# Scores by head over 64 partitions, output weights split early, expert rows turned earlier: one transformer layer, fp32, one core

### What is the reference?

```python
for l in range(DEPTH):                       # one layer, 2048 tokens, 1024 columns
    h = rms_norm(x, norm_mix_w[l]) * (1.0 + sc_mix) + sh_mix
    x = x + g_mix * hybrid_mixer(h, ...)
    h = rms_norm(x, norm_ffn_w[l]) * (1.0 + sc_ffn) + sh_ffn
    x = x + g_ffn * hierarchical_moe(h, ...) # 32 experts, 2 of them for each token
return rms_norm(x, final_norm_w)

def hybrid_mixer(h, ...):
    x_lru, y_lru, q, f_fwd, f_bwd, v_in, g = jnp.split(h @ w_in, cuts, axis=-1)
    lru = rms_norm((rg_lru(xc) + rg_lru(xc, reverse)) * gelu(y_lru), norm_lru_w)
    hg = hgrn2(q, v, f_fwd) + hgrn2(q, v, f_bwd, reverse)     # 8 heads of 64
    hg = rms_norm(hg, norm_hgrn_w) * silu(g)
    return jnp.concatenate([lru, hg], axis=-1) @ w_out

def hgrn2_chunk(state, qc, kc, vc, lf):      # the part that the chunk stage computes, in both directions
    b = jnp.cumsum(lf, axis=2)
    inter = jnp.einsum('bhtd,bhde->bhte', qc * jnp.exp(b), state)
    decay = jnp.exp(jnp.where(incl, b[:, :, :, None, :] - b[:, :, None, :, :], -jnp.inf))
    scores = jnp.einsum('bhtd,bhsd,bhtsd->bhts', qc, kc, decay)
    return inter + jnp.einsum('bhts,bhse->bhte', scores, vc)
```

### What does the change do?

Three parts. In the chunks the queries lose their zero halves: every raise works on tiles of 512 columns, not 1024, and each score product over 128 partitions and 128 columns becomes two over 64 partitions and 64 columns, one for each head, whose results go to different PSUM banks. The output weights are scaled and split as eight more pieces in the stage of the recurrence's inputs, stored, and loaded once the products of the projection are done, into the buffers that these leave; the clearing of 16 MB of `ybuf`, which was in that earlier stage, is issued by the chunks' DMA queue instead. In the experts the rows of the next window are turned halfway through the gate and up products, into a second pair of `x_hi` and `x_lo`, and ScalarE and VectorE prepare them ahead of the activation.

```diff
@@ mix_lru_inputs @@
-        PIECES_OF = [range(8 + (5 * gi) // 2, 8 + (5 * gi + 5) // 2) for gi in range(8)]
+        PIECES_OF = [range(8 + (7 * gi) // 2, 8 + (7 * gi + 7) // 2) for gi in range(8)]
...
+                if p >= 28:
+                    pool.dma_start(raw[p % 2][:].rearrange("p h n -> p (h n)"), t["w_out"][0, (p - 28) * P:(p - 27) * P, :]).then_inc(
+                        raw_in[p % 2], 16)
+                    return
...
+                if p >= 28:
+                    pool.wait_ge(lo_done, p + 1)
+                    pool.dma_start(t["wo2"][p - 28], w3[p % 2][:].bitcast(F32)).then_inc(w3_out[p % 2], 16)
...
-                    pool.dma_start(t["ybuf"][(SURE + u) * P:(SURE + u + 1) * P, :].rearrange("p (h n) -> p h n", h=2),
-                                   zeros[:].unsqueeze(1).to_broadcast([P, 2, BANK])).then_inc(zero_out, 16)
...
-            pool.wait_ge(zero_out, 16 * 32)
...
+                if p >= 28:
+                    k = p - 28
+                    at = (V_NORM_LRU + k) if k < CT else (V_NORM_HG + k - CT)
+                    dve.wait_ge(raw_in[p % 2], 16 * (p // 2) + 16)
+                    dve.scalar_tensor_tensor(out=raw[p % 2][:], in0=raw[p % 2][:], scalar=g["cols"][:, at:at + 1],
+                                             in1=g["gates"][:, 0, :].rearrange("p (h n) -> p h n", h=2),
+                                             op0=ALU.mult, op1=ALU.mult).then_inc(scaled, 1)
...
@@ mix_chunks @@
-        BY_HEAD = [P, 2, CT, P]
-        first = [sb(f"{n}_first", BY_HEAD if n[0] == "q" else W) for n in ("qf", "kf", "qb", "kb")]
-        mid = [[sb(f"{n}_mid{i}", BY_HEAD if n[0] == "q" else W) for i in range(2)] for n in ("qf", "kf", "qb", "kb")]
+        first = [sb(f"{n}_first", W) for n in ("qf", "kf", "qb", "kb")]
+        mid = [[sb(f"{n}_mid{i}", W) for i in range(2)] for n in ("qf", "kf", "qb", "kb")]
...
+                    for u in range(2 * n, 2 * n + 2):
+                        q.dma_start(t["ybuf"][(SURE + u) * P:(SURE + u + 1) * P, :].rearrange("p (h n) -> p h n", h=2),
+                                    zeros[:].unsqueeze(1).to_broadcast([P, 2, BANK])).then_inc(zero_out, 16)
+                    if n == FILLED:
+                        q.wait_ge(f_mm, UNITS)
+                        for k in range(KD):
+                            dst = hs[:, 2 * k:2 * k + 2, :, :] if k < CT else f_w[k - CT][:].rearrange(
+                                "p k a n -> p (k a n)").rearrange("p (h a n) -> p h a n", h=2, a=2)
+                            q.dma_start(dst.bitcast(F32), t["wo2"][k]).then_inc(g["wo_in"][k], 16)
...
-                        for half, at in enumerate(HALVES):
-                            last = dve.tensor_tensor(first[x][at, half, :, :], inp["q"][r][at, :, :], inp[gate][r][at, :, :],
-                                                     ALU.mult)
+                        last = dve.tensor_tensor(first[x][:], inp["q"][r][:], inp[gate][r][:], ALU.mult)
...
-                            dve.tensor_tensor(both_heads(QF, l + 1, 1 << l)[:, :, :, 1, :], both_heads(QF, l, 1 << l)[:, :, :, 1, :],
-                                              twice(pf[:, :, 0], 1 << l), ALU.mult)
...
+                        dve.tensor_tensor(half_of(QF, l + 1, l, 1), half_of(QF, l, l, 1), bcast_inner(pf[:, :, 0], 1 << l), ALU.mult)
+                        dve.tensor_tensor(half_of(QB, l + 1, l, 0), half_of(QB, l, l, 0), bcast_inner(pb[:, :, 1], 1 << l),
+                                          ALU.mult).then_inc(up_v, 1)
...
-                        out = bank[2 * ((l + 1) % 2) + j // 2][:, (j % 2) * 2 * P:(j % 2 + 1) * 2 * P]
                         for keys, queries, w in ((KF, QF, 1), (KB, QB, 0)):
-                            mm = pe.matmul(out.rearrange("p (h n two a) -> p h n two a", h=2, two=2, a=1 << l)[:, :, :, w, :],
-                                           arr(keys, l)[:, j, :],
-                                           arr(queries, l)[:, :, j, :].rearrange("p h (n two a) -> p h n two a", two=2,
-                                                                                 a=1 << l)[:, :, :, w, :],
-                                           start=True, stop=True)
+                            for half, at in enumerate(HALVES):
+                                out = bank[2 * ((l + 1) % 2) + half][:, j * P:(j + 1) * P]
+                                mm = pe.matmul(halves(out.unsqueeze(1), l)[:, :, w, :], arr(keys, l)[at, j, :],
+                                               halves(arr(queries, l)[at, j:j + 1, :], l)[:, :, w, :], start=True, stop=True)
...
@@ phase_output @@
-            for k, done in ((slice(0, CT), wo_in), (slice(CT, KD), wo_in2)):
-                q.dma_start(wo[:, k, :], t["w_out"][0].rearrange("(k p) n -> p k n", p=P)[:, k, :]).then_inc(done, 16)
...
-            for k in range(KD):
-                act.wait_ge(wo_done, k + 1)
-                nc.scalar.activation(wo_hi[:, k, :], wo[:, k, :], ACT.Copy).then_inc(wo_hi_done, 1)
...
-                dve.scalar_tensor_tensor(out=wo[:, k, :], in0=wo[:, k, :], scalar=g["cols"][:, at:at + 1],
-                                               in1=g["gates"][:, 0, :], op0=ALU.mult, op1=ALU.mult).then_inc(wo_done, 1)
-            for k in range(KD):
-                dve.wait_ge(wo_hi_done, k + 1)
-                dve.tensor_tensor(wo_lo[:, k, :], wo[:, k, :], wo_hi[:, k, :].bitcast(F32), ALU.subtract).then_inc(wo_split, 1)
...
-                        pe.wait_ge(wo_split, k + 1)
+                        pe.wait_ge(g["wo_in"][k], 16)
...
@@ phase_experts @@
-        x_hi = sb("e_x_hi", [P, KD, P], F32R)
-        x_lo = sb("e_x_lo", [P, KD, P], F32R)
+        x_hi = [sb(f"e_x_hi{r}", [P, KD, P], F32R) for r in range(2)]
+        x_lo = [sb(f"e_x_lo{r}", [P, KD, P], F32R) for r in range(2)]
...
                 split(w + 1, range(EARLY))
+                turned(w + 1, 1 - r)
                 dve.wait_ge(sg_done, w + 1)
                 dve.wait_ge(at_mm, w)
                 dve.tensor_tensor(prod[:], up_ps[:], sg[:], ALU.mult).then_inc(prod_done, 1)
-                turned(w + 1)
                 split(w + 1, range(EARLY, GU))
...
                     mm.then_inc(w_used[p], 1)
-                turn(w + 1, 1 - r, i + r)
+                    if p == EARLY - 1:
+                        turn(w + 1, 1 - r, i + r)
```

More of the change, by code:

```diff
@@ L345, in persistent2, with persistent3 @@
     g["token"] = sb("token", [P, TOK_TILES], I32)
+def persistent3(nc, ctx, g):
+    sb = lambda n, s, d=F32: ctx.enter_context(nc.sbuf_tensor(n, s, d))
     g["window"] = sb("window", [1, 4, WINDOWS + 3], I32)
@@ L391, in phase_mix @@
     mix_sem = own.enter_context(semaphores(nc))
+    g["hs"] = own.enter_context(nc.sbuf_tensor("h_slice", [P, KD, 2, BANK], F32R))
     with ExitStack() as ctx:
@@ L401, in phase_mix @@
             mix_scans(nc, t, g)
-        mix_chunks(nc, t, g)
+    g["fill_w"] = [own.enter_context(nc.sbuf_tensor(f"fill_w{i}", [P, KD, 2, P], F32R)) for i in range(4)]
+    g["wo_in"] = [mix_sem(f"wo_in{k}") for k in range(KD)]
+    mix_chunks(nc, t, g)
 def mix_lru_inputs(nc, t, g):
@@ L428, in mix_lru_inputs @@
         hi_done, lo_done, mm_done, evac, h_used = (sem(n) for n in ("w_hi_done", "w_lo_done", "xy_mm", "xy_evac", "xy_h_used"))
-        zero_set, zero_out, ea, lb_exp, chain = (sem(n) for n in ("zero_set", "zero_out", "softplus_exp", "lb_exp", "xy_chain"))
+        ea, lb_exp, chain, scaled = (sem(n) for n in ("softplus_exp", "lb_exp", "xy_chain", "wo_scaled"))
         block = ctx.enter_context(nc.Block())
@@ L459, in _ @@
                 weights(p)
-            pool.memset(zeros[:], 0.0).then_inc(zero_set, 1)
-            pool.wait_ge(zero_set, 1)
             for gi in range(8):
@@ L476, in _ @@
                     part_out(p - 2)
-            part_out(26)
-            part_out(27)
-            pool.wait_ge(zero_out, 16 * 32)
+            part_out(34)
+            part_out(35)
             for i in range(3):
@@ L482, in _ @@
             for i in range(2):
-                pool.wait_ge(w3_out[i], 16 * 6)
+                pool.wait_ge(w3_out[i], 16 * 10)
         @block.scalar
@@ L488, in high @@
                 act.wait_ge(raw_in[p % 2], 16 * (p // 2) + 16)
+                if p >= 28:
+                    act.wait_ge(scaled, p - 27)
                 if p >= 18:
@@ L544, in _ @@
             dve.tensor_scalar(lbt[:, 3, :], lbt[:, 2, :], -1.0, 1.0, ALU.mult, ALU.add)
-            for p in range(8, 28):
+            for p in range(8, 36):
                 low(p)
@@ L1075, in mix_chunks @@
         hs, h_in, lbt = g["hs"], g["h_in"], g["lbt"]
-        f_w = [sb(f"fill_w{i}", [P, KD, 2, P], F32R) for i in range(3)]
+        f_w = g["fill_w"]
+        zeros = sb("zeros", [P, BANK])
+        zero_set, zero_out = sem("zero_set"), sem("zero_out")
         f_stage = [sb(f"fill_stage{i}", [P, BANK]) for i in range(3)]
@@ L1151, in whole, with half_of @@
             return x.rearrange("p j (n two) -> p (j n) two", two=2)
```

(52 more changed lines are left out.)

21 lines of the change are left out of this document (4 added, 17 removed).

### Where does the old version spend its time?

How to read it: one execution, slowest core, us unless ns; L and a number is a source line. 1 busy time by engine, 2 the same in 40 slices (tenths; PEclk the granted TensorE clock), 3 DMA queues, 4 the chain that set the end, 5 groups by cost and what they waited for, 6 DMA issues and landing times. The chain is left out here.

```text
span 2835.9 us, 38892 instructions
## 1 busy us (share of the span) xinstructions
PE 2344.2 (83%) x11447; PEld 1891.9 (67%) x11448; DVE 1582.7 (56%) x1911; ACT 1204.2 (42%) x1650; POOL 1165.1 (41%) x1104
## 2 busy tenths in 40 slices
PE   6789949989699999987399960999999999999930
PEld 2358836667588888876388850777878777777720
DVE  1221136665287787888622233575565577676739
ACT  1422236654144444444211111555555556465624
POOL 1533321111165555566322215345343546345535
PEclk9889979999899999988699975999999999999965
DMA  8959933345744546521333315576585777877738
GB/s 300 353 213 347 365 145 137 140 149 205 245 149 151 185 143 214 164 64 45 99 119 134 132 60 156 181 271 255 211 291 220 274 274 282 305 267 257 294 142 354
DMA packets 313981, 587.95 MB, mean 207 GB/s; under 512 B 21632, under 2 KB 144632, under 8 KB 310411
## 3 DMA queue, kind: packets, MB, share of 16 engines
q1 hardware_dynamic: 267354, 415.51, 42.6%
q0 software_dynamic: 37296, 137.46, 12.9%
q10 hardware_dynamic: 9216, 33.56, 2.9%
HBM read 447.99 MB, written 138.46 MB: 207 GB/s over the span
## 5 line engine op out<-in xcount | busy, mean ns | idle before, releaser
L2186 DVE TENSOR_TENSOR e_w_lo<-e_raw,e_w_hi 128x2048 fp32r<-128x2048 f32 x128 | 375.8, 2973 | 117.3 <-ACT e_w_hi L2125 108.7
L2125 ACT ACTIVATE e_w_hi<-e_raw 128x2048 fp32r<-128x2048 f32 x192 | 357.2, 1908 | 150.1 <-issue 86.6
L2093 POOL TENSOR_TENSOR e_w_lo<-e_raw,e_w_hi 128x2048 fp32r<-128x2048 f32 x64 | 329.5, 5169 | 141.8 <-ACT e_w_hi L2125 134.4
L1587 PE MATMUL fill_ps<-h_slice,fill_w 128*128 128x512 f32 x864 | 224.9, 408 | 0.0
L2271 PE MATMUL e_gate_ps<-e_w_hi,e_x_hi 128*128 128x512 f32 x384 | 160.9, 419 | 40.8 <-DVE e_x_lo L2203 39.6
L1587 PEld LDWEIGHTS fill_ps<-h_slice,fill_w 128*128 128x128 f32 x864 | 160.7, 194 | 30.4
L1521 PE MATMUL h_bank<-qf_mid,kf_mid 128*128 128x128 f32 x768 | 153.5, 282 | 22.8 <-DVE score L1410 19.3
L1311 POOL TENSOR_TENSOR kf_mid<-kf_mid,pf 128x256 f32<-128x256 f32 x80 | 84.3, 1053 | 196.4 <-PE h_bank L1521 167.5
L2271 PE MATMUL e_up_ps<-e_w_hi,e_x_hi 128*128 128x512 f32 x384 | 157.5, 410 | 0.0
L2271 PE MATMUL e_up_ps<-e_w_lo,e_x_hi 128*128 128x512 f32 x384 | 156.0, 406 | 0.0
L2271 PE MATMUL e_up_ps<-e_w_hi,e_x_lo 128*128 128x512 f32 x384 | 155.7, 406 | 0.0
(11 more groups left out here) (375 smaller groups left out, 5541.7 us busy)
## 6 DMA issues: line engine op xcount, KB each, us to landing
e_raw<-in_expert_w_gate SPq DMA_DIRECT2D x128, 512.0 KB, 6.6
e_raw<-in_expert_w_up SPq DMA_DIRECT2D x128, 512.0 KB, 8.0
e_raw<-in_expert_w_down SPq DMA_DIRECT2D x64, 1024.0 KB, 6.5
h_slice<-hh SPq DMA_DIRECT2D x80, 512.0 KB, 6.1
fill_w<-w SPq DMA_DIRECT2D x36, 1024.0 KB, 5.8
ada<-in_ada_w SPq DMA_DIRECT2D x12, 2048.0 KB, 13.7
ybuf<-e_y ACTq DMA_DIRECT2D x48, 512.0 KB, 6.7
hh<-h_st POOLq DMA_DIRECT2D x32, 512.0 KB, 6.6
```

The costliest lines, as they stand in the source:

```text
L1587: mm = pe.matmul(fill_ps[u % 2][:], f_w[u % 3][:, k, a, :], hs[:, k, b, :], start=(k == 0 and term == 0), stop=(k == KD - 1 and term == 2))
L2093: pool.tensor_tensor(w_lo[p][:], raw[p][:], w_hi[p][:].bitcast(F32), ALU.subtract).then_inc(lo_done[p], 1)
L2125: nc.scalar.activation(w_hi[p][:], raw[p][:], ACT.Copy).then_inc(hi_done[p], 1)
L2186: dve.tensor_tensor(w_lo[p][:], raw[p][:], w_hi[p][:].bitcast(F32), ALU.subtract).then_inc(lo_done[p], 1)
```

### How long did it take before?

| | before |
|---|---|
| median of 3 runs | 2839.21 us (2838.91 to 2843.13) |
| the profiled execution | 2837.49 us, span 2835.9 us |
| TensorE matmul busy | 2344.2 us (83%) |
| VectorE busy | 1582.7 us (56%) |
| ScalarE busy | 1204.2 us (42%) |
| GpSimd busy | 1165.1 us (41%) |
| DMA | 587.95 MB, mean 207 GB/s |

### What was predicted before the run?

Chunks with projection products were taken as TensorE-bound, those without and the 36 us behind the last chunk as VectorE-bound. Savings of 20 + 12 + 18 + 25 = 75 us gave 2764 us, range 2715 to 2860.

### Faster or slower?

About level: a run takes 0.16% more time than it did.

| | before | after |
|---|---|---|
| median of 19 runs each | 2838.8 us (2831.35 to 2846.96) | 2843.5 us (2835.33 to 2846.91) |
| ratio to before | | 1.0016, 95% interval 1.0009 to 1.0024 |
| the profiled execution's span | 2835.9 us | 2841.9 us |

The change leaves the kernel's time almost as it was, 0.16% longer. The forecast was 75 us less.

The account below looks back on a forecast made before the run.

Parts of the forecast that it names:

- four gains: Whole kernel: 20 us unfilled chunks, 12 us filled chunks, 18 us output weights, 25 us experts, together 75 us less.
- The gain of the output weights: Start of output stage: of 36 us, about 18 us for first tile's load and split remain; 18 us go.
- the other 57 us: The gains outside the output weights: 20 us unfilled chunks, 12 us filled chunks, 25 us experts.
- the chunks' 32 us: Chunk stage: 20 us less in four chunks without projection products, 12 us less in twelve with them.
- the experts' 25 us: Experts: TensorE waits 39.6 us for split rows; turning them half a window earlier should remove 25 us.
- taken as even: Recurrence inputs: clearing that leaves and eight output-weight pieces that come were taken to cancel, no time change.
- forecast 12 us less: Twelve chunks with projection products: 1 us less each, as TensorE is idle under 2 us there.
- The way to a slower kernel: Scores: two heads' weight loads run serially, 1.8 us more a level, 151 us over 84; about 2947 us; one in five.
- TensorE's time of a level stays: Scores: records double from 16 to 32, but with heads side by side a level stays at about 1.9 us.
- forecast 20 us less: Four chunks without projection products, bound by VectorE (27.28 of 31 us busy): 5 us less each.
- 7 us each as forecast: Chunks: halved query products and lighter first and last levels take 7 us of VectorE work off each chunk.
- The VectorE bound: Chunks without projection products: VectorE, busy 27.28 of 31 us, was taken to set their length.

### Why was the prediction wrong?

**The main cause.** The forecast was 75 us less, made of four gains and no price. The gain of the output weights came and was larger than said (28.3 us in place of 18), and the stage of the recurrence's inputs, put at no change, took 25.2 us more and ate nearly all of it. Of the other 57 us that were forecast nothing arrived in sum: the chunks' 32 us turned into a loss of 11 us, as TensorE pays for each change between half-height and full-height products and as its clock sank, and the experts' 25 us into a gain of 6 us, as one wait took another's place. With 4 us more between output tile and experts, whose cause is open, the sum is 6 us more in the traces, and 0.16% (0.09 to 0.24%) by 19 runs each.

**The recurrence's inputs, "taken as even": the step that failed first.** The prediction set the clearing that leaves this stage against the eight pieces that come. But the clearing was hardly on the path: without clearing and without the eight pieces TensorE still waited 25.6 us at the stage's end, against 26.6 us with the clearing. The pieces were on it: with them it waits 46.7 us, and leaving them out, all else equal, let the scans begin 20.7 us earlier. A piece goes through one of two buffers: load, scale, copy, subtract, store. The timeline after, at the stage's end, ScalarE's and GpSimd's lines:

```profile
376.31 0.60 ACT L516 ACTIVATE xy_stage<-p_bank 128x512 f32<-128x512 f32 x1 [8.18 <-DMA projT<-xy_stage]
...
380.39 1.06 ACT L500 ACTIVATE w_part<-w_raw 128x1024 fp32r<-128x1024 f32 x1 [2.54 <-issue]
...
386.73 1.06 ACT L500 ACTIVATE w_part<-w_raw 128x1024 fp32r<-128x1024 f32 x1 [5.28 <-DMA wo<-w_part]
...
392.04 1.06 ACT L500 ACTIVATE w_part<-w_raw 128x1024 fp32r<-128x1024 f32 x1 [4.25 <-DMA wo<-w_part]
...
394.64 0.53 POOL L464 DMA_DIRECT2D wo<-w_part  x1 [4.78 <-DMA wo<-w_part]
```

The last pieces come every 5 to 6 us, each held back by the store of the one before last in its buffer, though TensorE had started its last product of the stage at 360.2 us. Ahead of them ScalarE waits 8.18 us for a store of the stage's own results, which GpSimd issues from 369.27 us, behind a piece's load and another's store. The stage's length was TensorE's 181 us plus this tail; the busy time of engines that were mostly idle (VectorE 3.59 us of the 40 from 300 to 340 us before) did not show it. The other 5 us are TensorE's own: in this stage its 768 records take 181.2 us from the first to the last in place of 176.6 (345 records in 80 us against 354). The kernel before with nothing but its tiles moved showed the same slower pace, so it comes with the addresses, at a granted clock of 1.00 in all cases. The prediction had no term for that.

**The chunks with projection products, forecast 12 us less, 11 us more.** The way to a slower kernel that the prediction gave one chance in five, that the two heads' weight loads would run one behind the other, is refuted: 32 records of 64 columns take the 1.8 us that 16 of 128 columns took. The step that failed is that TensorE's time of a level stays: it had no term for what lies between a level's scores and the projection products. Products over 64 partitions and products over 128 alternate, and each pair of changes costs about 0.3 us in the timeline: the first score comes 0.10 us later behind the projection products, its weight load starting only with it, and the first projection product comes 0.32 us in place of 0.15 behind the last scores. With the score part alone on the old kernel the twelve chunks took 475.7 us against 466.0, so the loss belongs to it and not to the clearing or the weights that the chunks now carry. With the number of changes doubled they took 49 us more, and the same edit where all products are 128 high 18 us more: 31 us for 84 more pairs of changes, of which an estimated 17 us are a lower granted clock (0.92 against 0.96 with mixed heights, 0.94 against 0.95 with one). By 0.27 us a pair, 84 pairs cost 23 us, and TensorE's busy time in the twelve chunks did grow by 20.7 us (441.4 to 462.1). TensorE's waits on VectorE, which the change did relieve, had only some 8 us to give there (23.3 us of waits on VectorE's copies before, the first chunk's start left out, 15.1 us after), and its idle time fell by 9.5 us. 20.7 less 9.5 us is the measured loss of 11. The kernel before with its tiles moved took 462.3 us for these chunks in place of 466.0, so the loss is known to some 4 us. The Trainium skill, page TensorE: Matmul & The Clock Gate, section on packing small matmuls by row and column tiling, says that a weight load overlaps with running products only if it goes to another row group; its paragraph on the mechanism also names a background weight buffer that a load may go to ahead of running products. The rows of the scores agree, four records in 0.22 us where two heads alternate, and so does the changed kernel, where the first half-height load does not start under the full-height products. In the kernel before a load of all 128 partitions starts under running products of all 128 (1179.91 us, 0.22 us ahead of its own product). The row-group rule alone is too strict for that, and the measurement decides.

**The chunks without projection products, forecast 20 us less, 0.2 us less.** The saving of work was sized right: with the scores alone VectorE's work in the last four chunks fell by 27.7 us (120.95 to 93.23), 7 us each as forecast. The VectorE bound did leave: TensorE's waits on VectorE's copies in these chunks fell from 35.4 to 9.5 us. The time fell by only 4.8 us. The step that failed is that nothing would take VectorE's place on the path. TensorE's busy time in the same chunks rose from 101.7 to 115.4 us, as its granted clock sank from 0.80 and 0.86 to 0.74 and 0.70 (busy time times clock is 83 us before and 84 us then, so the work is the same), and behind a wait of 1.67 us a level's products took 3.4 us in place of 1.8. TensorE's idle time fell by 18.4 us and its busy time rose by 13.7, so products at 1.2 GHz ate most of what VectorE gave. That this holds in all of these chunks is read from the busy times and was not isolated by a run, and why the clock fell is not shown. In the full change the 14th chunk loses another 7 us, 40.0 us long against 32.8 with the scores alone: its inputs are loaded by the same queue behind 8 MB of output weights, as the queue's timeline after shows.

```profile
1302.33 3.24 SPq L1280 DMA_DIRECT2D h_slice<-wo  x4
1305.61 3.04 SPq L1280 DMA_DIRECT2D fill_w<-wo  x4
1308.76 0.37 SPq L1193 DMA_DIRECT2D b_ff<-tiles  x1
```

GpSimd's keys of the next chunk start at 1329.08 us, after a wait for that load, and TensorE idles 10.36 us up to 1335.18. Whether moving the loads would save this was not tried.

**The output weights, forecast 18 us less, 28.3 us less.** Mechanism right, term too small: the start of the stage took 35.4 us and takes 7.1. The prediction left 18 us for the first tile's load and split; the first tile's load was issued at 1417.13 us and GpSimd worked on it from 1421.66, 4.5 us later, with no 4 MB of weights ahead of it in the queue, and TensorE's first product came 1.3 us behind that.

**The experts, forecast 25 us less, 6 us less.** The wait that was read, 39.6 us for the split rows, did go, down to 3.7. But it was the last of a chain on VectorE, not its cause. The timeline after, VectorE's lines of one window and TensorE's wait behind them:

```profile
1852.09 8.08 DVE L2169 TENSOR_TENSOR e_w_lo<-e_raw,e_w_hi 128x2048 fp32r<-128x2048 f32 x2 [2.44 <-ACT e_w_hi L2108]
...
1860.09 1.36 DVE L2178 TENSOR_SCALAR e_xt<-e_xt_ps,scale_ffn,shift_ffn 128x128 f32<-128x128 f32 x4
...
1861.94 1.22 DVE L2186 TENSOR_TENSOR e_x_lo<-e_xt,e_x_hi 128x1024 fp32r<-128x1024 f32 x1
1863.09 0.68 DVE L2210 TENSOR_TENSOR e_prod<-e_up_ps,e_sg 128x512 f32<-128x512 f32 x1
...
1863.83 0.66 PE L2265 MATMUL e_at_ps<-ident,e_prod 128*128 128x128 f32 x4 [2.02 <-DVE e_prod L2210]
```

Two subtractions of weight parts hold VectorE for 8 us, while GpSimd does its own pair. Before, the activation's product came next and the split rows last, and TensorE waited 2.43 us for them in the same window; after, the order is turned round, and it waits 2.02 us for the product. The wait changed its name, 35.9 us gone and 34 us new (21.8 us more for the product, 12.2 us unnamed). With the expert part alone taken back the stage took 967.4 us against 961.4; over all traces the gain is 6 to 15 us.

### What carries over to other kernels?

Before work is moved into a stage "with idle engines", look at what ends that stage: a wait of 26 us at its barrier said that a chain of loads and stores through two buffers, not TensorE, was last, and eight pieces added to that chain cost 21 us. Behind VectorE, which works in order, a wait of 39.6 us for one result shrank to 3.7 when the order changed, and waits of 25.0 us for another result and of 12.2 us that the profile does not name came in its place: look for the work that stands ahead in the queue. And half-height products side by side cost no TensorE time by themselves here, but count the changes between them and full-height products: 0.3 us a pair, in stretches where TensorE was 95% busy.

### What did the runs show of the hardware?

- Products over 64 partitions for two heads in different banks run side by side, weight loads included: 4 records in 0.22 us at full clock, as 2 records over 128 partitions.
- A pair of changes between the two heights costs about 0.3 us (0.10 us going in and 0.17 us coming out in the timeline; 0.2 to 0.37 us by the doubled changes, with and without the lower clock taken off).
- The pace of fp32r products of 512 columns changed with nothing but the tiles' addresses: 354 or 345 records in 80 us, 2.6% apart, at a granted clock of 1.00.
- The freed VectorE gave 4.8 of an expected 20 us where TensorE's granted clock sank from 0.80 to 0.74; the same products took 3.4 us at the lower level and 1.8 us at the upper.
